# Five norm factors applied behind the products, with the products' inputs made tile by tile, in a hybrid decoder step on one core

## The edit

1. Norms 0, 1, 3, 4: a tile's high part is round(x * g) without rstd, made by ACT right behind the tile's square (`a_tiles`), and its low part x * g - high by DVE in one instruction behind the tile's sum (`v_low`). The squares have two places in turn. Before mo0/mo1's last tiles the first feed-forward unit is split. For norm 3 the home of the high parts is free only for tiles 4 to 7 while "wo" runs; tiles 0 to 3 follow after it, and TensorE takes the tiles in the order 4 to 7, 0 to 3. For norms 1 and 4 the high parts have a home of their own, and the second slot of weight parts moves to hT.
2. The ones product comes behind the first group (feed-forward) or the second (memory attention) of the next product. In the feed-forward loop DVE multiplies both halves with rstd when it takes them out of PSUM, ACT takes silu in SBUF, DVE multiplies the two. In memory attention rstd cancels against the q norm but for its epsilon: DVE adds eps/D times the sum of squares (`v_floor`) before the root.
3. Norm 2: squares and sums of fo0 run beside the product; hT is x * g, even tiles by DVE, odd ones by ACT (`v_first_h`, `a_first_h`). Nine small products turn the sums so that they lie by token ("tx"). In QKV, q and k have the factor in their epsilon, v is multiplied by it when ACT copies it out. The sample rows' product comes behind the first group.
4. `pool_qb(k)` waits for `ca_ready` k, the CA factors of block k - 1.

```diff
@@ pool_qb
                 landed(L.e, ("Q", k - 1, 3))
+                L.need("ca_ready", k)
@@ v_resid
-                if l is not None and m in (1, 3):
-                    v_wsplit(L, l, MH + 2 + m // 2)
+                if after:
+                    after(m)
                 if m >= 1:
                     v_sum_squares(L, k, m - 1)
+                    if m - 1 >= late:
+                        v_low(L, k, m - 1, m - 1 - late, gain)
             v_sum_squares(L, k, KT - 1)
+            v_low(L, k, KT - 1, KT - 1 - late, gain)
+            for m in range(late):
+                v_low(L, k, m, KT - late + m, gain)
+        def v_low(L, k, m, n, gain):
+            L.need("h_hi", KT * (0, 1, None, 2, 3)[k] + n + 1)
+            L.did(nc.vector.scalar_tensor_tensor(out=hlo[:, m], in0=xT[:, m], scalar=gain(m),
+                                                 in1=h_home(k)[:, m].bitcast(F32), op0=ALU.mult, op1=ALU.subtract), "h_lo")
+        def a_high(L, k, m, gain):
+            L.did(nc.scalar.activation(h_home(k)[:, m], xT[:, m], ACT.Copy, scale=gain(m)), "h_hi")
+        def a_tiles(L, name, k, gain, before=None, late=0):
+            for m in range(KT):
+                if before:
+                    before(m)
+                a_square(L, name, k, m)
+                if name == "glu" and m == 0:
+                    full(L, ("glu", KT - 1, 1))
+                if m >= late:
+                    a_high(L, k, m, gain)
+            if late:
+                full(L, (name, KT - 1, 1))
+            for m in range(late):
+                a_high(L, k, m, gain)
@@ v_norm_split and a_round are gone; v_norm keeps the reciprocal alone
@@ pe_ffn, unit_step(u, i)
+                    if first and j == 0:
+                        pe_norm(pe, (1, 4)[l])
@@ a_ffn, unit_step
-                    nc.scalar.activation(sgb[:, u, half(h)], ps[:, m % 8, 0:HT], ACT.Silu) \
-                      .then_inc(S(f"bank_free{m % 8}"), 1)
+                    L.e.wait_ge(S(f"bank_free{m % 8}"), i + (m // 8 + 1))
+                    nc.scalar.activation(sgf[:, u, half(h)], sgf[:, u, half(h)], ACT.Silu).then_inc(S("gated"), 1)
@@ v_ffn, unit_step
+                for j in range(4):
+                    m, h = items[("fi", l, u, j)], half(j % 2)
+                    L.e.wait_ge(S(f"bank_full{m % 8}"), i + (m // 8 + 1))
+                    nc.vector.tensor_tensor(sgf[:, u, h] if j < 2 else act[:, k, h], ps[:, m % 8, 0:HT], rstd[:, h],
+                                            ALU.mult).then_inc(S(f"bank_free{m % 8}"), 1)
                 for h in range(2):
+                    L.e.wait_ge(S("gated"), 4 * i + (2 * FT * l + 2 * u + h + 1))
+                    nc.vector.tensor_tensor(act[:, k, half(h)], act[:, k, half(h)], sgf[:, u, half(h)],
+                                            ALU.mult).then_inc(S("act_made"), 1)
@@ v_memattn, scaled(h)
+                for i in range(2):
+                    b = full(L, ("mn", l, h, i))
+                    free(L, ("mn", l, h, i), v.scalar_tensor_tensor(out=rq[:, half(i)], in0=b[:, 0:HT], scalar=1.0 / MD,
+                                                                    in1=rstd[:, half(i)], op0=ALU.mult, op1=ALU.add))
+                L.need("rq_root", MH * l + h + 1)
+                L.recip(rq, rq)
@@ norm 2
+        def v_first_h(L):
+            for m in range(0, KT, 2):
+                if m == 0:
+                    L.settle()
+                    v_sum_squares(L, 2, KT - 2)
+                    full(L, ("fo0", KT - 1, 1))
+                L.did(nc.vector.tensor_scalar(hT[:, m], xT[:, m], g_mix(1, m), None, ALU.mult), "hv_ready")
+            v_sum_squares(L, 2, KT - 1)
+        def a_first_h(L):
+            for m in range(1, KT, 2):
...
+                L.did(nc.scalar.activation(hT[:, m], xT[:, m], ACT.Copy, scale=g_mix(1, m)), "ha_ready")
+            for m in (KT - 2, KT - 1):
+                a_square(L, "fo0", 2, m)
@@ lists of ACT and DVE (norms 3 and 4; 0 and 1 alike)
-            a_squares(L, "wo", 3)
+            a_tiles(L, "wo", 3, lambda m: g_mem(1, m), late=4)
             a_wsplit(L, 1, 0)
-            a_norm(L, 3)
             a_memattn(L, 1)
-            a_squares(L, "mo1", 4, 1)
-            a_split(L, 1, (0,), reuse=False)
+            a_tiles(L, "mo1", 4, lambda m: g_ffn(1, m), a_ahead(L, 1))
             a_norm(L, 4)
```

More of the change, by code:

```diff
@@ L1285, in pe_resid, with v_resid @@
                         filled(key, ins)
-        def v_resid(L, name, k, l=None):
+        def v_resid(L, name, k, after=None, gain=None, late=0):
             for m in range(KT):
@@ L1337, in v_norm_split, with v_floor @@
             L.settle()
-            l = (0, 1, 3, 4).index(k)
-            for m in range(KT + 1):
-                if m < KT:
-                    L.did(nc.vector.scalar_tensor_tensor(out=sq[:, m], in0=xT[:, m], scalar=gain(m), in1=rstd[:],
-                                                         op0=ALU.mult, op1=ALU.mult), "hs_ready")
-                if m >= 1:
-                    L.need("h_hi", KT * l + m)
-                    L.did(nc.vector.tensor_tensor(hlo[:, m - 1], sq[:, m - 1], hhi[:, m - 1].bitcast(F32),
-                                                  ALU.subtract), "h_lo")
-        def v_norm(L, k, gain):
-            landed(L.e, ("ssq", k, 0))
-            landed(L.e, ("ssq", k, 1))
-            L.did(nc.vector.reciprocal(rstd[:], rstd[:]))
-            L.settle()
-            for m in range(KT):
-                L.did(nc.vector.scalar_tensor_tensor(out=hT[:, m], in0=xT[:, m], scalar=gain(m), in1=rstd[:],
-                                                     op0=ALU.mult, op1=ALU.mult), "h_ready")
+        def v_floor(L, k):
+            for h in range(2):
+                b = full(L, ("ssq", k, h))
+                free(L, ("ssq", k, h), nc.vector.tensor_scalar(rstd[:, half(h)], b[:, 0:HT], EPS / D, EPS * EPS,
+                                                               ALU.mult, ALU.add))
         sgb = arena[:, 24592:24592 + 2 * T].rearrange("p (i t) -> p i t", i=2)
@@ L1807, in root @@
             def root(h):
-                for i in range(2):
-                    b = full(L, ("mn", l, h, i))
-                    if MH * l + h > 0:
-                        L.need("qn_ready", MH * l + h)
-                    free(L, ("mn", l, h, i), s.activation(rstd[:, half(i)], b[:, 0:HT], ACT.Sqrt, bias=epst[:],
-                                                          scale=1.0 / MD))
-            a_round(L, 2 * l)
+                landed(L.e, ("mn", l, h, 0))
+                landed(L.e, ("mn", l, h, 1))
+                L.did(s.activation(rq, rq, ACT.Sqrt), "rq_root")
             a_wsplit(L, l, 1)
@@ L2126, in pe_qkv @@
                     filled(("qkv", u, i), ins)
+                    if i == 0:
+                        b = fill(pe, ("qkv", u, "parts"))
+                        for k in range(KT):
+                            j = k % 4
+                            ins = t.matmul(b[NS * j:NS * j + NS, 0:RUNIT], hT[:, k, SEQ:], w[:, k, :], start=(k < 4),
+                                           stop=(k >= 4))
+                        filled(("qkv", u, "parts"), ins)
+                if u == 0:
+                    pe.wait_ge(S("ss_used"), (KT - 1) * 3)
+                    b = fill(pe, ("tx",))
+                    for n in range(9):
+                        sl = slice(n, SEQ, 4) if n < 4 else tsl(n - 4)
+                        ins = t.matmul(b[0:NS if n == 8 else P, 2 * n:2 * n + 2], rstd[:, sl], ones[:, 0:2], start=True,
+                                       stop=True)
+                    filled(("tx",), ins)
                 landed(pe, ("qkv", u, "parts"))
@@ L2156, in a_qkv @@
                     dst = Vt[:, :, g, RUNIT * hh:RUNIT * hh + RUNIT]
-                b = full(L, ("qkv", u, "parts"))
-                free(L, ("qkv", u, "parts"), s.activation(scr[:], b[:, 0:RUNIT], ACT.Copy))
+                order = 4 if kind > 0 and g == 0 else 0
                 for i in range(3):
                     b = full(L, ("qkv", u, i))
-                    if i < 2:
+                    if kind == 2 and i < 2:
+                        for c in range(2):
+                            t_ = 2 * i + c
+                            ins = s.activation(dst[:, t_], b[:, 256 * c:256 * c + 256], ACT.Copy,
+                                               scale=rx[:, order + t_:order + t_ + 1])
+                            if c:
+                                free(L, ("qkv", u, i), ins)
+                            else:
+                                L.did(ins)
+                    elif kind == 2:
+                        free(L, ("qkv", u, i), s.activation(dst[0:NS, 4], b[0:NS, 0:256], ACT.Copy, scale=rx[0:NS, 8:9]))
+                    elif i < 2:
                         free(L, ("qkv", u, i), s.activation(dst[:, 2 * i:2 * i + 2],
@@ L2165, in a_qkv @@
                         free(L, ("qkv", u, i), s.activation(dst[0:NS, 4], b[0:NS, 0:256], ACT.Copy))
+                    if i == 0:
```

(2 more changed lines are left out.)

226 lines of the change are left out of this document (130 added, 96 removed).

## What the kernel has to compute

```python
def rms_norm(x, g):
    return x * rsqrt(mean(x * x, -1) + EPS) * g
for i in range(2):
    x = x + mixer_i(rms_norm(x, norm_mix_g[i]))       # 0: state space + GLU, 1: window attention
    x = x + mem_attn(rms_norm(x, norm_mem_g[i]), ...) # q = rms_norm(h @ w_q, q_g)
    x = x + swiglu(rms_norm(x, norm_ffn_g[i]))        # (silu(h @ w_a) * (h @ w_b)) @ w_out
```

## Baseline

| | us |
|---|---|
| median of 3 runs | 2331.24 (2322.83 to 2332.71) |
| the profiled execution, its own time | 2333.83 |
| its span, first to last instruction | 2332.0 |
| PE busy | 2039.2 (87%) |
| DVE busy | 921.2 (40%) |
| ACT busy | 652.2 (28%) |
| POOL busy | 173.7 (7%) |
| mean granted TensorE clock | 0.93 |

### One profiled run, no edit

The page is one execution under the profiler, slowest core; times in us unless marked ns, Lnnn a source line. Parts: engine busy times, 40 slices in busy tenths (PEclk is TensorE's granted clock), DMA queues, the critical chain, the costliest instruction groups (busy, mean ns, idle before and its releaser), DMA issues.

```text
span 2332.0 us, 33852 instructions
## 1 busy us (share of the span) xinstructions
PE 2039.2 (87%) x14380; PEld 1819.9 (78%) x14380; DVE 921.2 (40%) x1615; ACT 652.2 (28%) x1109; POOL 173.7 (7%) x202
## 2 busy tenths in 40 slices
PE   4756799877899999997999999957797779999998
PEld 3545688754899999996989887742595579999998
DVE  3799622654432224224222017731455352222422
ACT  3322312432243333112222113321243233333311
POOL 0245000001000000000012100042000100000000
PEclk9877799897999999998999999988898889999999
DMA  5522424416223332220212220089321523333221
GB/s 132 165 51 34 79 67 151 145 37 253 55 73 90 90 89 75 75 87 19 73 60 83 94 69 1 1 253 252 109 76 52 217 60 90 85 90 97 75 75 64
DMA packets 219651, 217.97 MB, mean 93 GB/s; under 512 B 16968, under 2 KB 202900, under 8 KB 217492
## 3 DMA queue, kind: packets, MB, share of 16 engines
q1 hardware_dynamic: 201284, 142.61, 21.5%
q0 software_dynamic: 17120, 70.13, 9.1%
q10 hardware_dynamic: 1136, 3.64, 0.5%
HBM read 200.33 MB, written 11.83 MB: 91 GB/s over the span
## 4 chain that ended last, share of the span: by engine, by line
PE 64%; DMA 5%; DVE 4%; ACT 1%; POOL 1%; issue 1%; ACTq 0%; DVEq 0%; POOLq 0%; SPq 0%
PE ps L1466 14%; PE ps L1467 13%; PE ps L1468 13%; PE ps L2124 12%; PE ps L2277 2%; DMA arena<-in_cache_swa_k_dram 2%; DMA arena<-in_cache_swa_v_dram 2%; PE ps L2262 1%; PE ps L1283 1%; DMA arena<-in_cache_mem_v_dram 1%; PE ps L2252 1%; PE ps L2116 1%; PE ps L1740 1%; DVE arena L1341 1%; PE ps L2466 1%; PE ps L2266 1%
## 5 line engine op out<-in xcount | busy, mean ns | idle before, releaser
L1466 PE MATMUL ps<-h_hi_r,w_parts_r 128*128 128x272 f32 x1664 | 484.1, 291 | 18.3 <-DVE h_lo_r L1345 18.3
L1468 PE MATMUL ps<-h_hi_r,w_parts_r 128*128 128x272 f32 x1664 | 480.7, 289 | 0.0
L1467 PE MATMUL ps<-h_lo_r,w_parts_r 128*128 128x272 f32 x1408 | 408.1, 290 | 0.0
L1466 PEld LDWEIGHTS ps<-h_hi_r,w_parts_r 128*128 128x128 f32 x1664 | 316.2, 190 | 23.4 <-issue 16.2
L1468 PEld LDWEIGHTS ps<-h_hi_r,w_parts_r 128*128 128x128 f32 x1664 | 317.3, 191 | 0.0
L2124 PE MATMUL ps<-ring,hT 128*128 128x256 f32 x1152 | 272.1, 397 | 0.0
L2124 PEld LDWEIGHTS ps<-ring,hT 128*128 128x128 f32 x1152 | 259.9, 300 | 13.8 <-issue 7.4
L1467 PEld LDWEIGHTS ps<-h_lo_r,w_parts_r 128*128 128x128 f32 x1408 | 268.9, 191 | 0.0
L1454 ACT ACTIVATE w_parts_r<-ring 128x2048 fp32r<-128x2048 f32 (+1 forms) x76 | 128.6, 1692 | 395.9 <-PE ps L1468 395.9
L1460 DVE TENSOR_TENSOR w_parts_r<-ring,w_parts_r 128x2048 fp32r<-128x2048 f32 (+1 forms) x76 | 152.9, 2011 | 169.6 <-ACT w_parts_r L1454 169.3
L1467 PE MATMUL ps<-act_lo_r,w_parts_r 128*128 128x272 f32 x704 | 204.1, 290 | 0.0
(11 more groups left out here) (374 smaller groups left out, 3403.6 us busy)
## 6 DMA issues: line engine op xcount, KB each, us to landing
ring<-in_ffn_w_in_dram SPq DMA_DIRECT2D x88, 512.0 KB, 4.8
ring<-in_ffn_w_out_dram SPq DMA_DIRECT2D x16, 1408.0 KB, 6.3
ring<-in_attn_w_qkv_dram SPq DMA_DIRECT2D x18, 1024.0 KB, 5.1
ring<-in_mem_w_kv_dram SPq DMA_DIRECT2D x16, 1024.0 KB, 5.6
arena<-in_cache_mem_k_dram POOLq DMA_DIRECT2D x16, 1024.0 KB, 7.0
arena<-in_cache_mem_v_dram POOLq DMA_DIRECT2D x16, 1024.0 KB, 6.6
ring<-in_mem_w_q_dram SPq DMA_DIRECT2D x8, 1024.0 KB, 5.3
ring<-in_mem_w_o_dram SPq DMA_DIRECT2D x8, 1024.0 KB, 10.1
```

The lines of the kernel that those rows point to most:

```text
L1466: t.matmul(out, w[0][:, k, cs], xhi, start=start, stop=False)
L1467: t.matmul(out, w[0][:, k, cs], xlo, start=False, stop=False)
L1468: return t.matmul(out, w[1][:, k, cs], xhi, start=False, stop=stop)
```

## On the chip

Change in run time: -2.6%.

| | us, median (lowest to highest) | ratio to before, 95% interval |
|---|---|---|
| before | 2331.43 (2322.83 to 2332.71) | |
| after | 2270.00 (2265.89 to 2271.69) | 0.974 (0.9717 to 0.9764) |

The change takes 61 us off, 2.6%; the forecast of 2262 us was 8 us too low. The profiled execution of the changed kernel took 2271.3 us, with a span of 2269.6 against 2332.0. Its mean granted TensorE clock is 0.942, against 0.93.

What follows compares the result with a forecast made beforehand. TensorE was taken to bound the kernel, through its standstills and lower clock. Norms -61, state space -12 and added work +3 made -70 us, giving 2262 us; the 8-in-10 range was 2243 to 2286.

Steps and rivals of the forecast that it cites:

- Norms 1 and 4: Before the feed-forward parts: TensorE idle about 1 us each, clock kept, second unit's weights hidden; 2 us for both.
- Norm 0: Before query product 0: 4.8 us idle until the query weights' low split, 2.3 us lost to clock; 7.1 us.
- Norm 3: Before query product 1: late query weight split, 8.9 us until it is done, 2.3 us lost to clock; 11.2 us.
- Norm 2: Before QKV: TensorE starts after 4.5 us, clock costs 2.3 and nine small products 1.8; 8.6 us.
- The wrong step: In QKV: the added small vector work is hidden, having a unit of 16 us above it; no cost charged.
- State space: Q factors wait for CA: period 33 us instead of 37.0, last CA at 241.5 instead of 253.3; 12 us less.
- Added work: Feed-forward loop's end 0.7 us, twice; memory attention's q norm chain 0.8 us, twice; sum +3 us.
- A: State-space stage: contention moves to state work with full force, 1.58 us a step; gain only 1.6 us, 2271 us; chance 0.22.
- B: Norms 1 and 4: weight split or sum holds the last tiles back, 8 to 10 us more each; 2280 us; chance 0.10.
- C: Norms 0, 2, 3 at full clock, -7 us, or state products unhindered, -8 us; 2247 us; chance 0.13.
- D: Feed-forward loop becomes bound by handovers at unit ends; at 2.0 us of stop per unit, 2350 us; chance 0.04.
- E: Something before attention, such as mask building or cache loads, takes most of the gain back; 2325 us; chance 0.03.

Runs made afterwards that it cites:

- the best one: The changed kernel with sample rows' product first except in unit 0, the nine small products spread and the query split early: 2248.78 us, ratio 0.9653.

## Looking back

### Why the prediction was right, and its one wrong step

- **Norms 1 and 4.** "Idle: about 1 us each, and the clock stays": 0.88 and 0.90 us, clock 1.00 in both. The second unit's weights were forecast at T+12; with T = 605.64 their low split ends at 617.47 in the trace, and no wait of TensorE for them is in the list. The stages gave 16.7 and 15.0 of the 16.6 and 16.2 us; the 1.2 at norm 4 are within what this stage scatters between kernels (407.4 to 408.8).
- **Norm 0.** 4.8 us forecast, 4.81 measured, ended by the low split as said; 5.0 us of work at a clock of 0.50 lose 2.5 (2.3 forecast).
- **Norm 3.** 8.9 forecast, 8.59 measured, again ended by the query split. The clock is low until 1645.5, 4.4 us of work: 2.2 lost, 2.3 forecast.
- **Norm 2.** The stop is right (4.5, measured 4.63), and so is the total up to the end of unit 0: with 8.6 us left over an undisturbed unit of 16.75 it would take 25.35, and it took 25.4. That is partly luck: the nine small products took 3.05, not 1.8, and the clock took less, 1.5 (3.1 us at 0.52) for 2.3. In the kernels without the GpSimd wait and with the early query split, the clock was low for 6.8 us in and behind the same stop, for 3.4 in after, and unit 0 took 21.05 for 20.76.
- **The wrong step** is the last clause on QKV: "The added small vector work in QKV has a unit of 16 us above it". That is true of DVE and ACT, and it looks at the wrong engine. The moved sample rows' product was costed at nothing, though a step that is moved on TensorE is itself on the path: it now cuts a run of wide products in two, +5.0 us over 16 distances. And the clock's fall after the nine small products, 2.6 us (19.77 against 17.19; 1.4 in the kernels where it lasted 3.4 us), had no term at all. With +0.4 for unit 1 itself they are the 8.0 us that the stage lost again, so that it gave 2.2 us instead of 9.0. This is most of the 8 us between forecast and median.
- **State space.** A period of 33 us and a last CA at 241.5 were forecast; the CA ends at 142.97, 176.07, 208.56 and 241.12, so the periods are 33.1, 32.5 and 32.6. -12 forecast, -12.4 measured. For moved contention I charged 4 us a block; seven state products alone took 7 x 0.73 = 5.1, and 18.3 + 5.1 + 9.1 = 32.5. So the margin from 31.4 to 33 was right in size, but contention filled it, and not the late Q factors that it was meant for; TensorE does wait for those now, 17.2 us over three blocks.
- **Added work.** TensorE's longest wait for the q chain went from 7.8 to 8.4, twice (0.8 forecast, measured 0.65). The longest wait for the feed-forward loop's last low parts went from 2.3 to 2.8 (0.7 forecast, 0.5 measured). The units of the loop follow at the old pace. DVE's eviction in successive units of after:

```profile
861.13 0.44 DVE L1586 TENSOR_TENSOR arena<-ps,rstd 128x272 f32<-128x272 f32 x1 [2.56 <-PE ps L1496]
...
873.18 0.44 DVE L1586 TENSOR_TENSOR arena<-ps,rstd 128x272 f32<-128x272 f32 x1 [2.56 <-PE ps L1496]
```

12.05 us, against 12.07 in the earlier trace rows, and both find DVE waiting for TensorE.

**The rivals.** A (contention with full force) was near in its mechanism, 1.42 us a product of its 1.58, and wrong in its sum: the last CA came at 241.12, not 251.7, since the products with an input in PSUM took no longer, 424 ns as before. B (tiles not early) fell: 0.88 us; made true by hand, its price in one trace was 6.6 and 7.2 us a norm, a little under its 8 to 10. C (less lost to the clock) did not happen at norms 0 and 3; its -8 for unhindered states is also not what the prediction's bounds give, which is 28 - 12 = 16. D (the loop bound by handovers) fell: 12.05 us a unit. E (gain taken back before attention) was right about the place: 8 of norm 2's 10 us were lost again before attention. But it is TensorE's own work that took them, and they are a seventh of what E needed (58 of 70).

### What to carry to other kernels

When the bounding engine's own work is only moved, price the move: put the pieces beside their old and new neighbours, and look what the same pieces take in a long run and at a border. Here it paid to keep the run of wide products whole and the narrow ones together, 5.4 us. Tiny products between wide ones kept the clock up but lengthened the run that they stand in, and on top of the better order the stage gained nothing from it: try it, and read the stage. Where two engines contend for SBUF, order the steps so that the one on the path runs alone, and put the other beside steps that read PSUM; and where a norm stops the chain, apply the factor behind the product, then look which weight split, or which transfer, is late next.

### What the runs showed of the hardware that was not expected

- A run of wide products that is cut in two has a price of its own: the same 32 wide products (64 records) take 15.34 us in one run and 15.64 in two, whatever stands before them, a narrow product or turned tiles. The whole unit took 17.18 us with the narrow product in the middle and 16.75 with the narrow ones together, and came back to 16.75 when the order was undone.
- Nine fp32 products of two columns in a row took 3.05 us, 0.34 each, with the last of them at half clock, and 2.7 in two kernels with all of them at the full clock, against 0.49 for one of 256 columns. Behind them the granted clock was 0.50 for 6.8 us in after, and for 3.4 or 6.8 in the four other kernels with this row, although TensorE was never idle. Spread among wide products, in two kernels, they left it at 1.00.
- The same 768 records of window attention took 130.9 us at a mean granted clock of 0.93 and 126.4 at 0.97, in kernels that don't differ there. What sets where the clock falls in this stage stays open; with its sample part it holds 7.5 us of the difference between the spans of the changed kernel and the best one.
